# The start-up stage of a two-block transformer kernel: norm sums counted on TensorE, and its small loads issued by SyncE

**Trace summary.** How to read it: one execution, slowest core, us unless ns; L and a number is a source line. 1 busy time by engine, 2 the same in 40 slices (tenths; PEclk the granted TensorE clock), 3 DMA queues, 4 the chain that set the end, 5 groups by cost and what they waited for, 6 DMA issues and landing times.

```text
span 4443.4 us, 56608 instructions
## 1 busy us (share of the span) xinstructions
PE 3959.1 (89%) x22940; PEld 3365.2 (76%) x22940; DVE 1699.1 (38%) x3643; ACT 1468.5 (33%) x2337; POOL 1370.7 (31%) x466
## 2 busy tenths in 40 slices
PE   6899989998889998999889899999988878769998
PEld 5677878786777787878789788888877767657777
DVE  4725152332472515223333564111135555553111
ACT  3334242232242424223322562111124434432121
POOL 2121313333213132333322212222224454533333
PEclk8799999999889999999999999999999989879999
DMA  3131414433213141443311201212221111102232
GB/s 108 39 101 46 127 54 140 118 94 112 61 39 106 44 135 50 140 122 106 108 51 64 52 12 39 67 54 65 58 75 48 29 38 29 48 10 76 85 87 75
DMA packets 480270, 323.53 MB, mean 73 GB/s; under 512 B 31545, under 2 KB 476300, under 8 KB 480012
## 3 DMA queue, kind: packets, MB, share of 16 engines
q1 hardware_dynamic: 428608, 268.97, 21.0%
q10 hardware_dynamic: 51404, 50.94, 3.5%
HBM read 316.13 MB, written 2.16 MB: 72 GB/s over the span
## 4 chain that ended last, share of the span: by engine, by line
PE 48%; POOL 6%; DVE 6%; ACT 5%; issue 2%; SPq 0%; DMA 0%; ACTq 0%; DVEq 0%; POOLq 0%
PE psum L265 14%; PE psum L267 13%; PE psum L266 13%; POOL w_lo L87 3%; PE psum L768 2%; ACT w_hi L223 2%; PE psum L745 1%; PE psum L756 1%; POOL hg_factors L2934 1%; POOL hg_factors L2935 1%; PE psum L2708 1%; DVE hg_factors L2842 1%; DVE hg_factors L2843 1%; DVE hg_f L2899 0%; PE psum L1046 0%
## 5 line engine op out<-in xcount | busy, mean ns | idle before, releaser
L87 POOL TENSOR_TENSOR w_lo<-w_raw,w_hi 128x2048 fp32r<-128x2048 f32 (+3 forms) x278 | 1131.1, 4070 | 2719.9 <-ACT w_hi L223 2719.9
L223 ACT ACTIVATE w_hi<-w_raw 128x2048 fp32r<-128x2048 f32 (+3 forms) x278 | 471.9, 1698 | 1153.8 <-PE psum L267 1127.9
L265 PE MATMUL psum<-xF_hi,w_hi 128*128 128x512 f32 x1232 | 502.6, 408 | 63.5 <-POOL w_lo L87 19.9
L267 PE MATMUL psum<-xF_hi,w_lo 128*128 128x512 f32 x1232 | 492.2, 399 | 0.0
L266 PE MATMUL psum<-xF_lo,w_hi 128*128 128x512 f32 x1232 | 490.5, 398 | 0.0
L265 PE MATMUL psum<-ffn_h_hi,w_hi 128*128 128x512 f32 (+1 forms) x1056 | 379.9, 360 | 28.2 <-POOL w_lo L87 19.5
L266 PE MATMUL psum<-ffn_h_lo,w_hi 128*128 128x512 f32 (+1 forms) x1056 | 377.5, 357 | 0.0
L267 PE MATMUL psum<-ffn_h_hi,w_lo 128*128 128x512 f32 (+1 forms) x1056 | 377.5, 357 | 0.0
L265 PEld LDWEIGHTS psum<-xF_hi,w_hi 128*128 128x128 f32 x1232 | 237.9, 193 | 121.9 <-issue 51.7
L267 PEld LDWEIGHTS psum<-xF_hi,w_lo 128*128 128x128 f32 x1232 | 237.4, 193 | 55.0
L266 PEld LDWEIGHTS psum<-xF_lo,w_hi 128*128 128x128 f32 x1232 | 237.8, 193 | 50.1
(11 more groups left out here) (538 smaller groups left out, 8370.9 us busy)
## 6 DMA issues: line engine op xcount, KB each, us to landing
w_raw<-in_w_in_dram SPq DMA_DIRECT2D x54, 1024.0 KB, 5.2
ada_w<-in_ada_w_dram ACTq DMA_DIRECT2D x48, 1024.0 KB, 5.1
w_raw<-in_ffn_w_in_dram SPq DMA_DIRECT2D x88, 512.0 KB, 5.1
w_raw<-in_w_in_dram SPq DMA_DIRECT2D x82, 512.0 KB, 4.2
w_raw<-in_ffn_w_out_dram SPq DMA_DIRECT2D x32, 704.0 KB, 4.6
w_raw<-in_w_branch_dram SPq DMA_DIRECT2D x80, 256.0 KB, 4.5
w_raw<-in_hg_w_in_dram SPq DMA_DIRECT2D x32, 512.0 KB, 4.6
w_raw<-in_na_w_qkv_dram SPq DMA_DIRECT2D x12, 1024.0 KB, 5.1
```

The source lines that it names most:

```text
L87: return eng.tensor_tensor(pair.lo, src, pair.hi.bitcast(F32), ALU.subtract)
L223: act.activation(self.w(j).hi, self.raw_w(j), ACT.Copy).then_inc(*self.high_done.up(1))
L265: pe.matmul(out, left.hi, right.hi, start=first, stop=False)
L267: return pe.matmul(out, left.lo, right.hi, start=False, stop=last)
```

**Starting point.**

| | us |
|---|---|
| median of 3 runs | 4439.7 |
| lowest, highest | 4439.3, 4445.2 |
| the profiled execution's time | 4445.2 |
| its span | 4443.4 |
| PE busy | 3959.1 (89%) |
| DVE busy | 1699.1 (38%) |
| ACT busy | 1468.5 (33%) |
| POOL busy | 1370.7 (31%) |
| granted TensorE clock, mean | 0.938 of full speed |

**Reference program.**

```python
def rms_norm(x, g, eps=RMS_EPS):
    xf = x.astype(jnp.float32)
    y = xf * lax.rsqrt(jnp.mean(xf * xf, axis=-1, keepdims=True) + eps)
    return (y * g.astype(jnp.float32)).astype(x.dtype)

def rope_tables(positions, rot_dim):
    inv_freq = ROPE_THETA ** (-jnp.arange(0, rot_dim, 2, dtype=jnp.float32) / rot_dim)
    ang = positions.astype(jnp.float32)[..., None] * inv_freq
    return jnp.cos(ang), jnp.sin(ang)
...
    # second_block
    lbs = jnp.cumsum(jax.nn.softmax(hg_lower.astype(jnp.float32), axis=0), axis=0)
```

**Modification.**

- ScalarE issues no loads any more. The small loads (parameter rows, na_rpb, the rows for lambda) are issued by SyncE, behind x and ahead of mem and the weights. The store of `bias_rows` moves from ScalarE to SyncE, behind `C.start_weights`.
- The sums of squares are no longer accumulated by ScalarE over token rows. ScalarE squares each transposed bank of PSUM (8 banks of x, 4 of mem), and TensorE sums them over the features by matmuls with a column of ones (`count_squares`); VectorE copies a bank to hF or memF after its square.
- TensorE sums x ahead of the parameter rows' transposes, and mem at its end. ScalarE takes two roots (x, mem) in place of one, and its sines follow both.
- VectorE's cosines, lambda sums and the reciprocals take other places in its order. `C.ends` changes with it.

```diff
--- before.py
+++ after.py
@@ -1230,7 +1230,7 @@
         x = sb("rows_x", [P, TT, D])
         mem = sb("rows_mem", [P, 2, D])
         R = sb("parameter_rows", [P, 2, P])
-        sq, row_sums = sb("start_squares", [P, TT + 2, D]), sb("row_sums", [P, TT + 2])
+        sq = sb("start_squares", [P, KD, SEQ])
         pos_i, pos = sb("pos_i", [P, TT], I32), sb("pos", [P, TT])
         turns, ang, sinh = (sb(n, [P, TT, 24]) for n in ("turns", "ang", "sin_half"))
         rpb, wide_rows = sb("rpb", [P, 2, 31]), sb("wide_rows", [P, 2, 64])
@@ -1240,12 +1240,12 @@
         sub_gain, neg_lam = S.wide[:, 0:2 * P].rearrange("p (l k) -> p l k", l=2), S.wide[:, 2 * P:2 * P + 2]
         c_in = S.cols[:, S.at["c_2"][0]:S.at["c_2"][0] + 16].rearrange("p (c k) -> p c k", c=2)
         lower = S.of("hg_lower_2").rearrange("p (a h) -> p a h", a=4)
-        with C.stage("consts_in", "set_up", "x_in", "mem_in", "rows_in", "lam_in", "pos_in", "turned", "x_taken", "squared",
-                     "rooted", "inverted", "rows_turned", "cols_taken", "mem_turned", "mem_taken",
+        with C.stage("consts_in", "set_up", "x_in", "mem_in", "rows_in", "lam_in", "pos_in", "turned", "x_taken", "squared", "counted",
+                     "rooted", "inverted", "rows_turned", "cols_taken", "mem_turned", "mem_squared", "mem_taken", "mem_counted",
                      "steps", "sines", "dotted", "exped", "prepared", "sigmoids",
                      "rpb_in", "cleared", "shifted", "padded_in") as (
-                block, consts_in, set_up, x_in, mem_in, rows_in, lam_in, pos_in, turned, x_taken, squared,
-                rooted, inverted, rows_turned, cols_taken, mem_turned, mem_taken,
+                block, consts_in, set_up, x_in, mem_in, rows_in, lam_in, pos_in, turned, x_taken, squared, counted,
+                rooted, inverted, rows_turned, cols_taken, mem_turned, mem_squared, mem_taken, mem_counted,
                 steps, sines, dotted, exped, prepared, sigmoids, rpb_in, cleared, shifted, padded_in):
             step_count = []
             pieces = [(R[S.at[name][0] % P:S.at[name][0] % P + S.at[name][1], S.at[name][0] // P, :], ap)
@@ -1261,8 +1261,20 @@
                              allow_slow_non_contiguous=True).then_inc(*pos_in.up(16))
                 for m in range(TT):
                     sp.dma_start(x[:, m, :], w["x"][0, m * P:(m + 1) * P, :]).then_inc(*x_in.up(16))
+                for dst, src in pieces:
+                    sp.dma_start(dst, src).then_inc(*rows_in.up(16))
+                sp.dma_start(rpb[0:120], w["na_rpb_2"].rearrange("l h y x -> (l h y) x").rearrange("(p a) x -> p a x", a=2))\
+                  .then_inc(*rpb_in.up(16))
+                for l in range(2):
+                    one = bass.ds(l, 1)
+                    for dst, src in ((lp[:, l, :], bcast_row(w["diff_lambda"][one].rearrange("a i d -> a (i d)"), 256)),
+                                     (sub_gain[:, l, :], bcast_row(w["diff_norm_g"][one], P)),
+                                     (li[:, l, :], bcast_row(w["lam_init"][one], 2))):
+                        sp.dma_start(dst, src).then_inc(*lam_in.up(16))
                 sp.dma_start(mem[:, :, :], w["mem"][0].rearrange("(m p) d -> p m d", p=P)).then_inc(*mem_in.up(16))
                 C.start_weights(sp)
+                sp.wait_ge(*shifted.at(1))
+                sp.dma_start(S.bias_rows.rearrange("(p a) x -> p a x", a=2), wide_rows[0:120]).then_inc(*padded_in.up(16))
 
             @block.tensor
             def _(pe):
@@ -1272,45 +1284,44 @@
                     for m in range(TT):
                         last = pe.transpose(C.bank(k)[:, m * P:(m + 1) * P], x[:, m, k * P:(k + 1) * P], C.ident)
                     last.then_inc(*turned.up(1))
+                pe.wait_ge(*set_up.at(4))
+                pe.wait_ge(*x_taken.at(KD))
+                for k in range(KD):
+                    pe.wait_ge(*squared.at(k + 1))
+                    last = count_squares(C, pe, C.bank(7)[:, 0:TT], sq[:, k, :], k, KD - 1)
+                last.then_inc(*counted.up(1))
                 pe.wait_ge(*rows_in.at(16 * len(pieces)))
-                pe.wait_ge(*x_taken.at(1))
                 for t in range(2):
                     last = pe.transpose(C.bank(0)[:, t * P:(t + 1) * P], R[:, t, :], C.ident)
                 last.then_inc(*rows_turned.up(1))
                 pe.wait_ge(*mem_in.at(16))
                 for k in range(KD):
-                    if k % 2 == 0:
-                        pe.wait_ge(*x_taken.at(2 + k // 2))
                     for m in range(2):
                         c = 256 * (k % 2) + m * P
                         last = pe.transpose(C.bank(1 + k // 2)[:, c:c + P], mem[:, m, k * P:(k + 1) * P], C.ident)
                     if k % 2:
                         last.then_inc(*mem_turned.up(1))
+                pe.wait_ge(*rooted.at(1))
+                for k in range(KD):
+                    pe.wait_ge(*mem_squared.at(k // 2 + 1))
+                    last = count_squares(C, pe, C.bank(7)[:, 4:6], sq[:, k // 2, 256 * (k % 2):256 * (k % 2) + 256], k, KD - 1)
+                last.then_inc(*mem_counted.up(1))
 
             @block.scalar
             def _(act):
-                for dst, src in pieces:
-                    act.dma_start(dst, src).then_inc(*rows_in.up(16))
-                act.dma_start(rpb[0:120], w["na_rpb_2"].rearrange("l h y x -> (l h y) x").rearrange("(p a) x -> p a x", a=2))\
-                  .then_inc(*rpb_in.up(16))
-                for l in range(2):
-                    one = bass.ds(l, 1)
-                    for dst, src in ((lp[:, l, :], bcast_row(w["diff_lambda"][one].rearrange("a i d -> a (i d)"), 256)),
-                                     (sub_gain[:, l, :], bcast_row(w["diff_norm_g"][one], P)),
-                                     (li[:, l, :], bcast_row(w["lam_init"][one], 2))):
-                        act.dma_start(dst, src).then_inc(*lam_in.up(16))
+                for k in range(KD):
+                    act.wait_ge(*turned.at(k + 1))
+                    act.activation(sq[:, k, :], C.bank(k), ACT.Square).then_inc(*squared.up(1))
+                act.wait_ge(*counted.at(1))
+                act.activation(C.rstd[:, 0:TT], C.bank(7)[:, 0:TT], ACT.Sqrt, bias=C.eps6, scale=1.0 / D).then_inc(*rooted.up(1))
+                for q in range(4):
+                    act.wait_ge(*mem_turned.at(q + 1))
+                    act.activation(sq[:, q, :], C.bank(1 + q), ACT.Square).then_inc(*mem_squared.up(1))
+                act.wait_ge(*mem_counted.at(1))
+                act.activation(mem_rstd, C.bank(7)[:, 4:6], ACT.Sqrt, bias=C.eps6, scale=1.0 / D).then_inc(*rooted.up(1))
                 act.wait_ge(*steps.at(1 + TT + 2 + 3 + 1))
                 act.activation(S.sin[:, :, :], ang[:, :, :], ACT.Sin).then_inc(*sines.up(1))
                 act.activation(sinh[:, :, :], ang[:, :, :], ACT.Sin, scale=0.5).then_inc(*sines.up(1))
-                act.wait_ge(*set_up.at(4))
-                for m in range(TT + 2):
-                    act.wait_ge(*(x_in.at(16 * TT) if m < TT else mem_in.at(16)))
-                    act.activation(sq[:, m, :], x[:, m, :] if m < TT else mem[:, m - TT, :], ACT.Square,
-                                   accum_out=row_sums[:, m:m + 1]).then_inc(*squared.up(1))
-                act.wait_ge(*squared.at(TT + 2))
-                act.activation(row_sums[:, :], row_sums[:, :], ACT.Sqrt, bias=C.eps6, scale=1.0 / D).then_inc(*rooted.up(1))
-                act.wait_ge(*shifted.at(1))
-                act.dma_start(S.bias_rows.rearrange("(p a) x -> p a x", a=2), wide_rows[0:120]).then_inc(*padded_in.up(16))
                 act.wait_ge(*cols_taken.at(1))
                 act.activation(c_sig[:, :, :], c_in, ACT.Sigmoid).then_inc(*sigmoids.up(1))
                 act.wait_ge(*prepared.at(2))
@@ -1341,11 +1352,8 @@
                 for c in (c1, c2, c3):
                     step(dve.scalar_tensor_tensor(ang[:, :, :], turns[:, :, :], -c, ang[:, :, :], ALU.mult, ALU.add))
                 step(dve.tensor_scalar(ang[:, :, :], ang[:, :, :], 3.1415925, -3.1415925, ALU.min, ALU.max))
-                dve.wait_ge(*sines.at(2))
-                step(dve.tensor_tensor(sinh[:, :, :], sinh[:, :, :], sinh[:, :, :], ALU.mult))
-                step(dve.tensor_scalar(S.cos[:, :, :], sinh[:, :, :], -2.0, 1.0, ALU.mult, ALU.add))
                 for k in range(KD):
-                    dve.wait_ge(*turned.at(k + 1))
+                    dve.wait_ge(*squared.at(k + 1))
                     dve.tensor_copy(hF[:, k, :], C.bank(k)).then_inc(*x_taken.up(1))
                 dve.wait_ge(*cleared.at(1))
                 dve.wait_ge(*rpb_in.at(16))
@@ -1356,6 +1364,11 @@
                 step(dve.tensor_tensor(mx[:, :, :], lower[:, 0:2, :], lower[:, 2:4, :], ALU.max))
                 dve.tensor_tensor(e[:, 0:2, :], lower[:, 0:2, :], mx[:, :, :], ALU.subtract).then_inc(*prepared.up(1))
```

(19 more changed lines are left out.)

**Predicted.** It took the start-up chain through ScalarE's exponentials, GpSimd's low parts and the store of bias_rows to bound the start, with no slack behind: 4439.7 + 10.3 = 4450 us, 4443 to 4456 in 8 of 10 cases.

**After the run.** Change in run time: +0.65%.

The changed kernel takes 4468.1 us (median of 4 runs, 4463.8 to 4472.8) against 4439.5 us (median of 4 runs, 4432.6 to 4445.2): the ratio is 1.0065, 95% interval 1.0047 to 1.0084. It is 28.6 us slower. The forecast was 4450 us.

A forecast was written before the change was run, and what follows sets the result against it.

The forecast's parts named there:

- the right chain: Start-up stage: ScalarE's last exponentials, high parts of two weight tiles, GpSimd's low parts, VectorE's last small operations, next stage's transposes.
- the sign and the place: First 35 us: next stage starts between 44 and 46.5 us, today 35.3, +9 to +11 us; slower by over 0.2% at 0.63.
- the price of a count: TensorE's counting matmuls: weight loads priced like mem's transposes, 1.91 us for 16, so 3.8 us for x's 32.
- The sum for ScalarE: Start-up stage: copies end near 17.1 us, counts and roots reach about 24.6, exponentials end near 29.6, today 23.3.
- The stretch from the second root to the exponentials: ScalarE: sines, sigmoid and exponentials, each behind a table load, run from about 24.6 to near 29.6 us.
- the store: bias_rows on SyncE: issued only near 41.5 us, lands in 2.4 us, behind a 4.8 us weight load perhaps later.

**Why the prediction was too low: the right chain, with the counting matmul mis-sized.**

**The main cause.** The change adds 48 one-column matmuls for the sums of squares and puts them between ScalarE's squares and its roots. In the changed kernel they take 12.79 us for x and 6.83 us for mem, 19.6 of the 29.2 us by which the next stage starts later. Three runs carry it, beside which the kernel before took 4436.3 us: with counting and the new order of work alone, all loads and the store left on ScalarE, the kernel took 4462.3 us (1.0063 of before, 1.0048 to 1.0078); with the moved loads and store alone it took 4448.7 us (1.0025, 1.0014 to 1.0036); and with 36 of the 48 counts left out of the changed kernel it took 4454.3 us, and the next stage started 16.2 us sooner.

The other 9.6 us are two parts. The store of bias_rows on SyncE is 4.6. The remaining 5.0 are read from the trace and no run separates them: mem's transposes now stand between the two rounds of counting (3.4 us from their start to the first count of mem), and the sines with their table load, which ran before x had been squared, now stand ahead of the exponentials (1.8 us); smaller gaps add to it, and one root's table load now hides under the counting.

**Right: the sign and the place.** The prediction said that ScalarE's last exponentials set when the weights' two parts can be made, that what delays them delays everything, and that nothing behind has slack. Measured, the next stage starts at 64.5 us in place of 35.3, and from there to the end the two executions take 4407.9 and 4408.1 us. In four executions of other variants this rest took 4399 to 4402 us, so it varies by some 9 us with the same code behind the stage. The medians of the two whole kernels, 28.6 us apart, say the same as the traces: nothing of the delay came back.

**Wrong: the price of a count.** The prediction priced a counting matmul like one of mem's transposes, 1.91 us for 16, and so put 3.8 us for the 32 counts of x, and in the 3.7 us that it gave mem's transposes, squares, counts and the two roots together there were at most 1.9 for the 16 counts of mem. They took 12.8 and 6.8 us, 13.9 us more. Two factors make it. The first is the call itself. A float32 counting matmul is two pairs of weight load and matmul in the trace, the transposes are one: the records say x64 for 32 calls, and at full clock 8 calls took 1.92 us, 0.24 each, against 0.12 for a transpose. Weight loads show as busy for 12.73 of the 12.79 us of x's counts, and each call writes one column. At this price the 48 counts would be 11.5 us, 5.8 more than forecast. The second factor is the clock, which was at half for nearly all of it: 0.40 us for one call. The Trainium skill's "FP8 and Floating Point Precision", in "TensorE Precision Notes", says that a true FP32 product needs 4 passes through the array; the trace shows two pairs of records for a call, which agrees with it in that the call is no single pass, and the measured 0.24 and 0.40 us decide the price. A look at the same helper elsewhere in the kernel before would have told the first factor: at full clock its records follow each other at 0.11 us there, and there are two to a call.

```profile
2229.88 1.04 PE L551 MATMUL psum<-consts,squares 128*128 128x1 f32 x8
2230.78 0.36 PE L551 MATMUL psum<-consts,gained_squares 128*128 128x1 f32 x2
```

**Wrong: the clock was left out.** The prediction took its prices from rows at full clock, before 20 us, and put them behind that point without asking for the clock there. The granted clock fell to 0.50 about a microsecond after counting began and stayed there to the end of the stage, although PE showed as fully busy until 42.8 us. At 0.24 us each the 48 counts would be 11.5 us and not 19.6; the 16 transposes of mem took 3.62 us and not 1.91. So by this estimate about 8.1 + 1.7 = 9.8 us of the loss is half speed; without it the loss would still be some 19 us, and the forecast was 10.3. Whether counting brought the fall about stays open: in the kernel before, which counts nothing here, the clock fell at about 22.2 us, with PE idle since 19.16. The half speed is not the same in each execution either: in one of the changed kernel with its store back on ScalarE the clock fell at about 23.3 us and was back at full for most of mem's counts, which then took 4.05 us. The Trainium skill's "TensorE: Matmul & The Clock Gate", in "What's actually happening", says that "the default state is throttled, and activity releases the throttle"; the kernel before agrees, with its fall 3 us after PE's last work; in the changed kernel the clock fell with PE busy, so the busy share that the profile prints did not show that the clock would be kept.

**Smaller misses ahead of the counts.** The prediction had x land 1.5 us sooner, near 10.2 us, without ScalarE's loads beside it; it landed at 11.28 us, 0.5 sooner, and in two further executions with the loads moved in the same way at 12.10 and 12.51 us, later than the 11.74 before, so no gain is shown. Counting began at 19.4 us and not at 17.1. ScalarE's squares came at 0.85 us a bank, waiting for TensorE, whose 32 transposes of x took 6.51 us; in the kernel before they took 5.46, and in the run with 36 counts left out, whose order of work is the same, 5.47. The granted clock shows as 1.00 in all three, so the cause of this microsecond stays open. The sum for ScalarE: its exponentials were to end at 29.6 us and ended at 48.0, 18.4 late, of which 13.9 by the counts, 1.7 by mem's transposes and 2.3 by the later beginning; the last 0.5 are the roots and hand-overs around mem, for which the sum left no time, as 1.9 for transposes and 1.9 for counts alone make 3.8 of its 3.7 us. The stretch from the second root to the exponentials, forecast as 5.0 us, took 4.9.

**Right: the store.** The prediction had the store of bias_rows stand on SyncE behind the fourth weight load, which waits for the second low part, and land 2.4 to 5 us after its issue. It was issued at 59.90 us and landed 4.4 us later, and TensorE's wait ended with it, 4.85 us after VectorE's last operation. With the store on ScalarE this hand-over took 0.25 us. The late arrival of mem, which the change also brings, cost nothing here: with the moved loads and store alone the exponentials came 4.8 us later, but in the changed kernel mem landed near 21.0 us and the counting of x lasted until 32.2.

**What to carry to other kernels.**

A matmul with one column of output is not cheap because it writes little: here it cost two weight loads, 0.24 us at full clock where a transpose of the same shape cost 0.12. Take such a price from rows of the same call, and read the granted clock at the place where the new work will run, not only where the row stands. Work that is moved from a spare engine's accumulator to another engine has to be counted as a hand-over each way; here ScalarE's sums by token row took 1.04 us for 1024 elements and waited only for the rows to land. And a store that the next stage waits for has no business behind loads that wait for something themselves.

**What the runs showed of the hardware.**

- The granted clock fell to 0.50 at about 20.5 us, in the middle of a stretch of counting in which PE and its weight loads showed as busy throughout. It fell in all six profiled executions, between 20.4 and 23.3 us after the first instruction, whether PE was idle, transposing or counting. Executions differ: counts of the same mem data took 6.83 us in two kernels and 4.05 us in another, where the clock was back for most of them.
- A VectorE operation on 128 x 1 elements took 4.36 us when it fell beside GpSimd's subtraction of two 128 x 2048 tiles; the next one of another kind took 4.49. The first takes 0.16 us when it comes again behind GpSimd's work. Before the change the two are 4.37 and 4.48 us, so they explain none of the difference; there they set the stage's end, and in the changed kernel the store does. The Trainium skill's "SBUF — State Buffer", in "SBUF: two separate sides", calls the port pair that the two share "an exclusive lock, not a bandwidth split", and the trace agrees: each of the two operations ends with one of GpSimd's two, which together take 8.95 us.
